# A fifth projection unit in another order: value splits, key turns and the scaling of the second score

## The diff under test

In the fifth unit the rotation of a tile stands right behind the next tile's projection, and the split of its values behind the next tile's power. Keys are turned two places behind their projection instead of three, so one tile less is left over at the end of the unit. The first query tile's rotation moves from before the first score into that score's step. The second query tile's power and the last sub-norm's sums move one score later, behind the scaling of the second score; the spread of that norm moves with them.

```diff
@@ in project()
-        if len(unturned) > (2 if unturned[0][0] in DIFF_UNITS else 3):
+        if len(unturned) > 2:
             steps.append(("qk", *unturned.pop(0)))
@@ the loop over units and tiles
             project(u, t)
             steps += [] if u else [*(("qk_low", *turned_now.pop(0)) for _ in turned_now[:]), *low]
+            roped_now = [unroped.pop(0)] if len(unroped) > 1 else []
+            steps += [("rope", *name) for name in roped_now]
...
             if u not in DIFF_UNITS:
                 steps.append(("head_add", u, t))
-            if len(unroped) > 1:
-                steps.append(("rope", *unroped.pop(0)))
             if u not in DIFF_UNITS:
                 steps.append(("head_root", u, t))
+            steps += [("values", *name) for name in roped_now]
@@ behind the loop
-    steps += [*turn_keys(unturned.pop(0)), ("rope", *unroped.pop(0)), ("proj", *q_first), *diff_late(last, 0), *turn_keys(unturned.pop(0))]
-    steps += [("sumsq", last - 1), ("mem_load",), ("block_hi", 0), ("block_lo", 0), ("proj", *q_second), *diff_late(last, 1), *turn_keys(unturned.pop(0))]
+    steps += [("rope", *unroped[0]), ("values", *unroped.pop(0)), *turn_keys(unturned.pop(0)), ("proj", *q_first), *diff_late(last, 0), *turn_keys(unturned.pop(0))]
+    steps += [("sumsq", last - 1), ("mem_load",), ("block_hi", 0), ("block_lo", 0), ("proj", *q_second), *diff_late(last, 1)]
...
-    steps += [("rope", *q_first), *diff_late(last, 2)]
+    steps += diff_late(last, 2)
@@ the loop over the scores
         if i == 0:
-            steps += [("sumsq", last), *(("head_" + part, *q_second) for part in ("sums", "add", "root"))]
-        if i == 2:
+            steps += [("rope", *q_first), *(("head_" + part, *q_second) for part in ("sums", "add"))]
+        if i == 1:
+            steps += [("head_root", *q_second), ("sumsq", last)]
+        if i == 3:
             steps.append(("spread", last))
@@ GpSimd
                     rope(u, t)
-                    if t < NK:
+                    if u in DIFF_UNITS and t < NK:
                         split_values(u, t)
+                elif kind == "values" and what[1] < NK:
+                    split_values(*what)
```

## The computation

```python
h = rmsnorm(x, norm_mix_g)
dq, dk, dv, gq, gk, gv = split(h @ w_in)
d_out = rmsnorm(diff_attention(rope(dq), rope(dk), dv, lam)) * (1 - lambda_init)   # 4 heads
gq, gk = axial_rope(rmsnorm(gq)), axial_rope(rmsnorm(gk))                         # per head of 64
g_out = softmax(gq @ gk.T / 8) @ gv                                              # 8 heads, 2 key heads
x = x + concat(d_out, g_out) @ w_out
x = x + cross_attention(rmsnorm(x), rmsnorm(mem))                                # 256 memory tokens
x = x + (silu(a) * b) @ w_down       # [a|b] = conv3(rmsnorm(x) @ w_up)
y = rmsnorm(x, final_norm_g)
```

## Where the time went without the edit

| | |
|---|---|
| median of 3 runs | 633.18 us (624.78 to 633.72) |
| the profiled execution's own time | 627.12 us |
| span of its slowest core | 625.6 us (cores 614.3 to 625.6) |
| busy: PE / DVE / ACT / POOL | 563.5 / 435.3 / 367.2 / 236.8 us |
| mean granted TensorE clock of that core | 0.963 of full speed |

### One profiled run, no edit

The page is one execution under the profiler, slowest core; times in us unless marked ns, Lnnn a source line. Parts: engine busy times, 40 slices in busy tenths (PEclk is TensorE's granted clock), DMA queues, the critical chain, the costliest instruction groups (busy, mean ns, idle before and its releaser), DMA issues.

```text
span 625.6 us, 14402 instructions; the slowest of 8 cores (614.3 to 625.6 us)
## 1 busy us (share of the span) xinstructions
PE 563.5 (90%) x4478; PEld 546.1 (87%) x4478; DVE 435.3 (70%) x854; ACT 367.2 (59%) x779; POOL 236.8 (38%) x479
## 2 busy tenths in 40 slices
PE   2766899999999869889999899899999999999994
PEld 1766789999999759879999788899999999999993
DVE  4576357465666784988777494657599999996652
ACT  4697736454557555657666464436476666665540
POOL 3437568487684774751122002610022333330000
PEclk9979889999999987989999999999999999999997
DMA  8454101112021132422433273335467766767731
GB/s 229 161 153 118 52 27 52 32 46 52 27 76 28 26 106 98 139 89 79 155 104 102 67 213 106 130 107 174 122 199 201 200 199 202 199 187 209 228 112 54
DMA packets 25338, 76.01 MB, mean 122 GB/s; under 512 B 3632, under 2 KB 6704, under 8 KB 25136
## 3 DMA queue, kind: packets, MB, share of 16 engines
q1 hardware_dynamic: 25264, 75.09, 40.9%
HBM read 74.24 MB, written 0.84 MB: 120 GB/s over the span
## 4 chain that ended last, share of the span: by engine, by line
PE 54%; DVE 18%; issue 11%; POOL 5%; ACT 4%; DMA 3%; SPq 2%; DVEq 1%; POOLq 0%; ACTq 0%
DVE blk_lo L1520 6%; PE bank L852 6%; PE bank L796 6%; PE bank L797 6%; PE bank L798 6%; DVE conv L1716 4%; PE bank L769 3%; PE bank L771 3%; PE bank L770 3%; PE bank L853 3%; PE turned L912 2%; DMA x_raw<-in_x_turned 2%; PE ps_o L939 2%; DVE up L1724 2%; PE ps_s L769 1%
## 5 line engine op out<-in xcount | busy, mean ns | idle before, releaser
L1520 DVE TENSOR_TENSOR blk_lo<-blk_raw,blk_hi 128x1024 fp32r<-128x1024 f32 (+1 forms) x104 | 125.1, 1205 | 20.0 <-ACT blk_hi L1193 19.4
L1193 ACT CAST blk_hi<-blk_raw 128x1024 fp32r<-128x1024 f32 (+1 forms) x108 | 110.4, 1024 | 26.9 <-PE bank L853 15.9
L796 PE MATMUL bank<-wkv_hi,xk_hi 128*128 128x256 f32 x320 | 96.5, 302 | 11.6 <-DVE xk_lo L1415 10.8
L797 PE MATMUL bank<-wkv_lo,xk_hi 128*128 128x256 f32 x320 | 94.0, 294 | 0.0
L798 PE MATMUL bank<-wkv_hi,xk_lo 128*128 128x256 f32 x320 | 93.9, 293 | 0.0
L796 PEld LDWEIGHTS bank<-wkv_hi,xk_hi 128*128 128x128 f32 x320 | 65.0, 203 | 13.2 <-issue 11.8
L758 POOL TENSOR_TENSOR gated<-conv 128x206 f32<-128x206 f32 x22 | 34.0, 1546 | 84.3 <-DVE conv L1718 72.3
L797 PEld LDWEIGHTS bank<-wkv_lo,xk_hi 128*128 128x128 f32 x320 | 64.9, 203 | 0.8
L798 PEld LDWEIGHTS bank<-wkv_hi,xk_lo 128*128 128x128 f32 x320 | 64.9, 203 | 0.0
L771 PE MATMUL bank<-h_hi,blk_lo 128*128 128x208 f32 x224 | 62.5, 279 | 0.0
L769 PE MATMUL bank<-h_hi,blk_hi 128*128 128x208 f32 x224 | 62.3, 278 | 0.0
(11 more groups left out here) (264 smaller groups left out, 1886.6 us busy)
## 6 DMA issues: line engine op xcount, KB each, us to landing
blk_raw<-in_blocks SPq DMA_DIRECT2D x100, 512.0 KB, 4.2
w_raw<-in_w_in_units SPq DMA_DIRECT2D x22, 384.0 KB, 3.3
x_raw<-in_x_turned SPq DMA_DIRECT2D x8, 512.0 KB, 8.0
blk_raw<-in_blocks SPq DMA_DIRECT2D x8, 384.0 KB, 4.3
x_raw<-in_mem_turned SPq DMA_DIRECT2D x2, 512.0 KB, 6.0
mem_raw<-in_mem_turned SPq DMA_DIRECT2D x1, 1024.0 KB, 7.4
xq_raw<-in_window_turned SPq DMA_DIRECT2D x1, 832.0 KB, 11.2
x<-in_window_turned SPq DMA_DIRECT2D x1, 832.0 KB, 5.2
```

The lines of the kernel that those rows point to most:

```text
L796: nc.tensor.matmul(out, x[0][:, k, :], w_hi[:, k, :], start=k == 0, stop=False)
L797: nc.tensor.matmul(out, x[0][:, k, :], w_lo[:, k, :], start=False, stop=False)
L1193: nc.scalar.copy(blk_hi[:, b % RING, 0:k, :], blk_raw[:, b % RAWS, 0:k, :]).then_inc(blk_hi_done, 1)
L1520: nc.vector.tensor_tensor(blk_lo[:, b % RING, 0:k, :], blk_raw[:, b % RAWS, 0:k, :], f32(blk_hi[:, b % RING, 0:k, :]), ALU.subtract).then_ ...
```

## On the chip

Slower: a run takes 0.87% more time than it did.

Over 20 runs each the kernel took 630.55 us (median) against 625.17 us before; the ratio is 1.0087, with a 95% interval of 1.0074 to 1.0099. It is slower by 0.9%, about 5.4 us. The prediction took its base from the median of the first three runs, 633.18 us, of which two lie 8 us above nearly all the others. All ratios here leave out disturbed runs. The profiled execution took 629.74 us.

A forecast was written before the change was run, and what follows sets the result against it. The prediction took POOL's in-order queue to set the pace from about 200 to 280 us. A smaller backlog (1 to 2 us) and the first scores (1 us) gave 2 to 3 us less; against 633.18 us it predicted 629, range 620 to 634.

The forecast's parts named there:

- score part: In the first scores the second scaling comes earlier, but the first query rotation, 4.2 us long, moves ahead: 1 us gained.
- The split behind the power: Fifth unit, POOL: the value split falls into the 1.0 us wait for DVE's scaling, saving about 0.65 us a tile.
- the sum: Smaller backlog behind the sixth projection, 1 to 2 us, plus 1 us in the first scores: 2 to 3 us less.
- Two places behind cost one POOL period: Sixth projection starts behind tile 6's keys, not tile 5's: 3.7 to 4 us more, taking back nearly all the gain.
- what the loop gives: POOL's rotation, split, power and wait per tile get shorter: 4 to 5 us over seven key tiles of the fifth unit.
- the hole: TensorE's idle time ahead of the sixth projection, claimed to remain at 2 to 3 us.
- The clock falls again behind the hole: After TensorE's wait at the sixth projection the granted clock drops again; it was 0.50 after the earlier 2.80 us wait.
- The way to the other side: Keys two places behind leave TensorE waiting every slot, late rotation stalls some 2 us: about 637 us; over 2% slower 0.03.
- The base: Whole kernel: the starting time before the change, taken as 633.18 us, median of three runs spreading from 624.78 us.

## Looking back

### Why the prediction was wrong

The forecast was 2 to 3 us less. The kernel took 630.55 us against 625.17 us, 0.9% more (ratio 1.0087, interval 1.0074 to 1.0099).

**The main cause.** The change puts a tile's rotation, and with it DVE's scaling by the head's norm, right behind the next tile's projection. Before, the work of nearly a whole slot (the time between two projections) lay between POOL's power of a tile and the scaling that needs it; now hardly any does. DVE works in order, so its score maxima and key splits now stand behind a scaling that waits for POOL's power. DVE's wait for that power in the fifth unit grew from 5.3 to 13.1 us on the slowest core. With this order alone, the keys still turned three places behind and the old score part, the unit took 58.3 us against 54.9, that is 3.4 us where the changed kernel's grew by 4.0, and the kernel was slower by a ratio of 1.0077 (1.0021 to 1.0132). With only the value split of that order the unit took 54.6 us, so it's the early rotation that costs.

How it costs is read from the traces. With the new order alone TensorE no longer waited for rotated keys on core 6 (6.2 us before), but 4.4 us for exponentials and 5.0 us for key splits. One wait was 4.07 us long, and behind it the granted clock was 0.72 from 206 to 218 us where it had been 1.00. The Trainium skill says in "PSUM — Partial Sum Buffer", section "Engine vs sequencer instructions", that the queues of ScalarE, VectorE and GpSimdE are strictly first in, first out. These traces agree: the maximum began at 205.72 us, right behind the scaling that had waited 2.23 us, though its score was there at about 201.5 us. The maximum isn't the only thing that is held up: with the rotation put behind it the unit still took 57.9 us, and TensorE waited up to 3.90 us for a key split that stood behind the scaling. How the 3.4 us divide between the maxima, the splits and the clock is not shown. In the changed kernel the clock was no part of it: from 182 to 242 us it was 0.90 before and after, and TensorE was busy for 48.5 us in place of 52.4.

Point by point:

- **The split behind the power frees about 0.65 us for each tile, 4 to 5 us in all.** This is the step that failed first. The split did fall into POOL's wait, which shrank from 0.99 to 0.42 us. In the changed kernel POOL's waits for the scaling even fell from 10.5 to 5.8 us in all, the size that had been said. But its waits for DVE's sums, ahead of the power, rose from 2.1 to 7.1 us. The saving of one engine was multiplied by the tiles as if nothing else had a loop of nearly the same length. With that split moved alone the unit gained 0.3 us and the time did not measurably change (0.9977, 0.9940 to 1.0014). There ACT, which copies a projection out only once the values of the tile three before are split, waited 7.7 us for splits in place of 5.1, and TensorE waited 0.93 us for DVE's key split.
- **The early rotation had no price in the sum.** The sum read POOL's queue and not DVE's, in which the same step puts a scaling. That was the missing term: 3.4 us on the unit together with the value split, where the split alone gave 0.3 us back.
- **Two places behind cost one POOL period, which takes back what the loop gives.** The sixth projection does start behind one more rotation, and the hole ahead of it was 2.96 us, where 2 to 3 us had been said. But the saving that it should have cancelled against wasn't there. The distance alone, with the rotation at its old place, made the unit 24.3 us longer (79.2 us, ratio 1.0378), since turn, score, maximum, scaling and rotation then close a loop over a single tile. On top of the new order it came with only 0.6 us more of the unit (58.3 to 58.9 us). So the early rotation is what makes the short distance bearable, and neither pays.
- **The clock falls again behind the hole.** That held: the granted clock was 0.50, the lower level of 1.2 GHz, from 236 to 240 us. TensorE had been busy for 1.04 of the 4 us ahead of 232 us. The same level had been there before, from 232 to 236 us, and the clock from 182 to 242 us was the same 0.90 before and after, so it explains no difference of the changed kernel.
- **The score part gives 1 us.** Wrong in sign up to the third exponential. The second scaling did go ahead of the power and the norm, but TensorE needed the rotated queries first and waited 3.4 us for them. Alone this made the way from the unit to the third exponential 1.4 us longer, and at the end no difference could be measured (ratio 1.0004, 0.9961 to 1.0047). In the changed kernel that way was 2.5 us longer. How much of these 2.5 us reaches the end there is open.
- **The way to the other side** was named, with TensorE waiting in every slot and a stall of some 2 us at the queries. Both were seen, five waits for rotated keys with 10.5 us in all against four with 6.7 us, and 3.4 us at the queries. The 637 us that went with it is more than the 630.55 us measured, and the waits in every slot were laid to the short distance. The waits of TensorE for keys do come with the short distance, but the unit was 3.4 us longer already without it. The mistake was to hold a loss for the unlikely case and to give its larger part no cause.
- **The base.** The forecast of 629 us started from a median of 633.18 us of three runs, and lies 4.2 us under it where its own sum gave 2 to 3. The kernel before takes 625.17 us over 20. That the measured 630.55 us lies near the forecast is luck: a base 8 us too high hid a change with the wrong sign.

### What to carry to other kernels

A step that is moved in a shared order moves in every engine's queue. For each engine that takes part in it, read what now stands behind it and what the step will wait for there; a scaling that waits for another engine holds up everything behind it. Before a saving on one engine is multiplied by the number of tiles, look for the second loop that is nearly as long. And when the distance between making and using a tile is cut, walk the loop from the use back to the next making: if it closes within one slot, every latency in it adds up.

### What was not expected of the hardware

Two small POOL operations took 1.62 us together instead of 0.60 us when DVE combined two probability tiles at the same time. The timelines of core 6 of the kernel before show it, POOL first and DVE second. The second POOL row is the same pair without a combination beside it:

```profile
201.41 1.62 POOL L645 TENSOR_TENSOR rot<-nat,axial_sin 128x64 f32<-128x64 f32 x2
...
206.72 0.60 POOL L645 TENSOR_TENSOR rot<-nat,axial_sin 128x64 f32<-128x64 f32 x2
```

```profile
201.29 1.28 DVE L1513 SCALAR_TENSOR_TENSOR prob<-prob,coef 128x1024 f32<-128x1024 f32 x1 [0.17 <-DVE coef L1509]
```

So a rotation's price depends on what DVE does beside it. A power on POOL shows the same: in the kernel with the new order and the rotation behind the maximum it took 1.61 us on core 6 at 218.30 us, beside such a combination, and 0.71 us at 222.99 us without one. The Trainium skill says in "SBUF — State Buffer", section "SBUF: two separate sides", that VectorE and GpSimd share a pair of ports, and that between a VectorE instruction with two SBUF inputs and one of GpSimd that reads SBUF whichever starts first holds them for its whole length. The trace agrees: DVE's operation reads two tiles in SBUF, started first and lasted 1.28 us, and the POOL pair took 1.02 us longer.
